# A hybrid attention and MLP block on eight cores: later loads of two key weights, pooling sums in the key sweep, and a new order for the first up tiles

### What does this kernel compute?

```python
h = concat([meta, x], axis=1)                     # 16 + 2048 rows of 1024
z = rmsnorm(h, norm1_g) @ w_in                    # q, k, v, forget logits, u
F = cumsum(log_sigmoid(f_logit + b_f))
a = softmax(q k^T / 8 + F[t] - F[s], s <= t) v    # 8 heads of 64
d[g] = mean of u[g] over the last (2, 4, 8, 16) frames - u[g]
p = (d @ w_pool) * pool_scale                     # 4 groups of 128
h = h + concat([a, p]) @ w_out
up = causal_dwconv(rmsnorm(h, norm2_g) @ w_up, conv_w, conv_b)   # 3 taps
h = h + (silu(gate half of up) * value half of up) @ w_down      # d_ff 2688
out = rmsnorm(h, normf_g)[16:]
```

### What does the change do?

There are three parts.

1. *Key weight loads.* k0 and k1 stay behind the x loads of blocks 1 and 2; k2 and k3 move from blocks 3 and 4 to blocks 4 and 5.
2. *Pooling sums.* `windows` moves on POOL from head 0 of the attention to the key sweep, ahead of the low parts of head 0's keys; its buffers `wsum` move to memory under pair slot c. The high parts of the means are made in head 0 at n = 3 to 6 in place of head 1 at n = 8 to 11, so that POOL's low parts follow in head 0 and `key_lo(2)` comes behind them. The high parts of the pool and out weights in heads 2 and 4 move from n = 8 and 10 to n = 13 and 15.
3. *First up tiles.* On DVE `scale_up(1, 0)` and `scale_up(1, 1)` move ahead, each behind a convolution of step 0, and the splits spread around them. The scaling of tile 1 writes the buffer that the convolution has read, so it waits for `conv_done`. ACT makes the high part of value 3 behind that of the hidden tile.

```diff
@@ -173,2 +173,3 @@
 KEY_SLOTS, KEY_RAW = 10, 4
+KEY_LOADS = [1, 2, 4, 5]
 EARLY_ITEMS = 5
@@ -234,3 +235,3 @@
 
-        WV, (k1_even, K2, slots_c), slots_d = region(
+        WV, (k1_even, K2, slots_c), (_, wsum), slots_d = region(
             2 * 2 * KT * VH * 4,
@@ -239,2 +240,3 @@
                         [pair("slot_c", [P, D], at)]),
+            lambda at: (sb("under_wsum", [P, 3 * L], F32, at), [sb(f"wsum{s}", [P, UN], F32, at) for s in range(2)]),
             lambda at: [pair(f"slot_d{s}", [P, D], at) for s in range(3)])
@@ -260,3 +262,3 @@
 
-        xT, xk, (prob, o_sb, sums, cat32, dd, wsum, run_second) = region(
+        xT, xk, (prob, o_sb, sums, cat32, dd, run_second) = region(
             2 * KT * (META + 4 * P) * 4,
@@ -267,3 +269,2 @@
                         sb("cat32", [P, KT, QN], F32, at), pair("dd", [P, GROUPS, QN], at),
-                        [sb(f"wsum{s}", [P, UN], F32, at) for s in range(2)],
                         [sb(f"run_second{e}", [P, QN], F32, at) for e in range(2)]))
@@ -469,4 +470,4 @@
                 load_x(b, 1)
-                if b < 5:
-                    load_weights(AT["k", b - 1])
+                if b in KEY_LOADS:
+                    load_weights(AT["k", KEY_LOADS.index(b)])
             for x in range(len(KEY_ITEMS)):
@@ -543,16 +544,2 @@
 
-            pool.wait_ge(v_done, ALL_V)
-            for s in range(2):
-                key_rows(s)
-            rows = head_rows(0)[0]
-            for c in range(CHUNKS):
-                pool.wait_ge(khi_done[0], c + 1)
-                cols = chunk_cols(c)
-                nc.gpsimd.tensor_tensor(K1[0][rows, cols], K32[rows, 0, cols], K2[0][rows, cols].bitcast(F32),
-                                        ALU.subtract).then_inc(klo_done, 1)
-                pool.wait_ge(klo_done, c + 1)
-
-            pool.wait_ge(proj_out, PROJ_UNITS)
-            nc.gpsimd.memset(sums[:, :], 1.0).then_inc(sums_set, 1)
-            pool.wait_ge(sums_set, 1)
             steps = 0
@@ -583,6 +570,21 @@
 
-            key_lo(1)
+            pool.wait_ge(v_done, ALL_V)
+            for s in range(2):
+                key_rows(s)
+
+            pool.wait_ge(proj_out, KEY_UNIT)
             for g in range(GROUPS):
                 windows(g)
-            key_lo(2)
+            rows = head_rows(0)[0]
+            for c in range(CHUNKS):
+                pool.wait_ge(khi_done[0], c + 1)
+                cols = chunk_cols(c)
+                nc.gpsimd.tensor_tensor(K1[0][rows, cols], K32[rows, 0, cols], K2[0][rows, cols].bitcast(F32),
+                                        ALU.subtract).then_inc(klo_done, 1)
+                pool.wait_ge(klo_done, c + 1)
+
+            pool.wait_ge(proj_out, PROJ_UNITS)
+            nc.gpsimd.memset(sums[:, :], 1.0).then_inc(sums_set, 1)
+            pool.wait_ge(sums_set, 1)
+            key_lo(1)
             for g in range(GROUPS):
@@ -592,3 +594,3 @@
             pool.wait_ge(dlo_done, GROUPS)
-            for h in range(3, HEADS):
+            for h in range(2, HEADS):
                 key_lo(h)
@@ -625,3 +627,3 @@
 
-                        act.wait_ge(v_done, ALL_V)
+                        act.wait_ge(d_done, GROUPS)
                     elif STAGED < i < STAGED + 4:
@@ -821,6 +823,6 @@
                             copy_o(done)
-                    if h + 1 in OUT_EARLY and n in (8, 10):
-                        split_hi(OUT_EARLY[h + 1][(n - 8) // 2])
-                    if h == 1 and n >= 8 and n < 8 + GROUPS:
-                        g = n - 8
+                    if h + 1 in OUT_EARLY and n in (13, 15):
+                        split_hi(OUT_EARLY[h + 1][(n - 13) // 2])
+                    if h == 0 and 3 <= n < 3 + GROUPS:
+                        g = n - 3
                         act.wait_ge(d_done, g + 1)
@@ -887,3 +889,4 @@
                     nc.scalar.activation(gate8[:, 0, 0:1], ones[:, 0:1], ACT.Sqrt)
-                for i in ahead[1:]:
+                late = 2 if j == 0 else len(ahead)
+                for i in ahead[1:late]:
                     split_hi(i)
@@ -894,2 +897,4 @@
                 nc.scalar.activation(hid[s].hi[:, :], cv[1][s][:, :], ACT.Copy).then_inc(hid_hi, 1)
+                for i in ahead[late:]:
+                    split_hi(i)
             def gains(m):
@@ -1234,2 +1239,5 @@
                 dve.wait_ge(up_done, u + 1)
+                if j == 1:
+
+                    dve.wait_ge(conv_done[w], j)
                 nc.vector.tensor_tensor(up[w][:, :], up_ps[u % 3][:, 0:QN], rstd[:, 0:QN], ALU.mult).then_inc(up_out, 1)
@@ -1259,9 +1267,25 @@
 
+            def product(j):
+                dve.wait_ge(silu_done, j + 1)
+                dve.wait_ge(conv_done[1], j + 1)
+                nc.vector.tensor_tensor(cv[1][j % 2][:, :], cv[0][j % 2][:, :], cv[1][j % 2][:, :], ALU.mult) \
+                    .then_inc(prod_done, 1)
+
             scale_up(0, 0)
             scale_up(0, 1)
-            for i in range(LATE + KT + 1, AT["gate", 0] + AHEAD):
+            split_lo(AT["gate", 2])
+            convolve(0, 0)
+            scale_up(1, 0)
+            split_lo(AT["value", 2])
+            convolve(0, 1)
+            scale_up(1, 1)
+            product(0)
+            for i in step_splits(0)[:1]:
                 split_lo(i)
-            for j in range(FT):
+            hidden_lo(0)
+            for i in step_splits(0)[1:]:
+                split_lo(i)
+            for j in range(1, FT):
                 ahead = step_splits(j)
-                if j:
+                if j > 1:
                     scale_up(j, 0)
@@ -1273,3 +1297,3 @@
                 convolve(j, 0)
-                if 1 <= j < FT - 1:
+                if 1 < j < FT - 1:
                     scale_up(j, 1)
@@ -1279,6 +1303,3 @@
                 convolve(j, 1)
-                dve.wait_ge(silu_done, j + 1)
-                dve.wait_ge(conv_done[1], j + 1)
-                nc.vector.tensor_tensor(cv[1][j % 2][:, :], cv[0][j % 2][:, :], cv[1][j % 2][:, :], ALU.mult) \
-                    .then_inc(prod_done, 1)
+                product(j)
                 for i in ahead[2:]:
```

### Where does the old version spend its time?

The page is one execution under the profiler, slowest core; times in us unless marked ns, Lnnn a source line. Parts: engine busy times, 40 slices in busy tenths (PEclk is TensorE's granted clock), DMA queues, the critical chain, the costliest instruction groups (busy, mean ns, idle before and its releaser), DMA issues.

```text
span 599.5 us, 10587 instructions; the slowest of 8 cores (595.2 to 599.5 us)
## 1 busy us (share of the span) xinstructions
PE 558.4 (93%) x4032; PEld 536.2 (89%) x4032; DVE 425.5 (71%) x777; ACT 317.7 (53%) x605; POOL 74.8 (12%) x61
## 2 busy tenths in 40 slices
PE   1999997899999999998998999997999999999993
PEld 1999996899999999887787888997999999999992
DVE  4795656677374537677868773778788988898875
ACT  6664635674765321276766677673344344434444
POOL 0000000001200001385526330000000000000002
PEclk9999997999999999999999999998899999999998
DMA  8944231430354322110311132655446555555502
GB/s 241 327 120 107 71 96 38 148 128 22 86 142 106 87 69 81 43 36 2 107 36 35 37 95 83 202 186 178 139 153 198 178 177 182 198 182 177 177 1 70
DMA packets 28465, 71.07 MB, mean 119 GB/s; under 512 B 2560, under 2 KB 16000, under 8 KB 27776
## 3 DMA queue, kind: packets, MB, share of 16 engines
q1 hardware_dynamic: 28416, 70.41, 40.0%
HBM read 65.12 MB, written 1.05 MB: 110 GB/s over the span
## 4 chain that ended last, share of the span: by engine, by line
PE 57%; DVE 28%; issue 7%; ACT 6%; DMA 1%; DVEq 0%; SPq 0%; ACTq 0%; POOL 0%; POOLq 0%
PE bank L1309 23%; PE bank L1355 15%; PE bank L1475 8%; DVE cv L1252 7%; DVE slot_d_lo L919 3%; DVE slot_a_lo L919 3%; DVE cv L1246 2%; PE bank L1424 2%; PE bank L1465 2%; PE bank L1466 2%; DVE xT_lo L927 2%; PE bank L1337 2%; ACT slot_d_hi L633 2%; DVE cv L1282 1%; DMA raw<-in_w_q 1%
## 5 line engine op out<-in xcount | busy, mean ns | idle before, releaser
L716 ACT ACTIVATE prob<-bank,gate 128x258 f32<-128x258 f32 (+2 forms) x136 | 62.5, 470 | 51.0 <-PE bank L1466 24.3
L1475 PE MATMUL bank<-prob,V 128*65 128x258 f32 (+2 forms) x272 | 79.1, 374 | 1.5 <-ACT sums L729 1.5
L1355 PE MATMUL bank<-WV_hi,xT_hi 128*128 128x260 f32 x272 | 79.3, 291 | 0.0
L1355 PE MATMUL bank<-WV_hi,xT_lo 128*128 128x260 f32 x272 | 77.7, 286 | 0.0
L1355 PE MATMUL bank<-WV_lo,xT_hi 128*128 128x260 f32 x272 | 77.5, 285 | 0.0
L1309 PE MATMUL bank<-xk_hi,WK_hi 128*128 128x416 f32 (+1 forms) x160 | 56.4, 352 | 0.0
L1309 PE MATMUL bank<-xk_hi,WK_lo 128*128 128x416 f32 (+1 forms) x160 | 55.6, 347 | 0.0
L1309 PE MATMUL bank<-xk_lo,WK_hi 128*128 128x416 f32 (+1 forms) x160 | 55.5, 347 | 0.0
L1465 PE MATMUL bank<-Q,K 128*128 128x258 f32 (+2 forms) x136 | 52.4, 386 | 0.3 <-DVE K L988 0.3
L1355 PEld LDWEIGHTS bank<-WV_hi,xT_hi 128*128 128x128 f32 x272 | 52.2, 192 | 0.2
L1355 PEld LDWEIGHTS bank<-WV_lo,xT_hi 128*128 128x128 f32 x272 | 52.1, 192 | 0.2
(11 more groups left out here) (250 smaller groups left out, 1727.8 us busy)
## 6 DMA issues: line engine op xcount, KB each, us to landing
raw_late<-in_w_gate SPq DMA_DIRECT2D x21, 512.0 KB, 3.6
raw_late<-in_w_value SPq DMA_DIRECT2D x21, 512.0 KB, 4.5
raw_late<-in_w_down SPq DMA_DIRECT2D x21, 512.0 KB, 3.5
x_raw<-in_xb SPq DMA_DIRECT2D x14, 512.0 KB, 5.7
raw<-in_xk SPq DMA_DIRECT2D x32, 208.0 KB, 3.1
K<-K SPq DMA_DIRECT2D x8, 516.0 KB, 4.2
raw_late<-in_w_out SPq DMA_DIRECT2D x5, 512.0 KB, 6.5
raw_first<-in_w_u SPq DMA_DIRECT2D x4, 512.0 KB, 15.0
```

The lines of the kernel that those rows point to most:

```text
L716: nc.scalar.activation(prob[s % PROBS][:, c0:QN], score_ps[s % 3][:, c0:QN], ACT.Exp, scale=SCALE, bias=gate[:, n, h:h + 1]).then_inc(exp_ ...
L1355: mm = nc.tensor.matmul(v_ps[v % 4][:, 0:VH], x.part(a)[:, k, cols], WV.part(c)[:, w0:w0 + VH], start=k == 0 and y == 0, stop=k == KT - 1 ...
L1475: nc.tensor.matmul(o_ps[h % 2][0:VD, c0:QN], V32[:, n, h, :], prob[s % PROBS][:, c0:QN], start=n == 0, stop=True, skip_group_check=True).t ...
```

### How fast was the old version?

| | |
|---|---|
| three runs of the kernel before | 601.93, 603.21, 610.9 us (median 603.21) |
| the profiled execution | 601.49 us, span 599.5 us on its slowest core |
| spans of the eight cores | 595.2 to 599.5 us, mean granted clock 0.984 to 0.990 |
| busy, share of the span | PE 93%, DVE 71%, ACT 53%, POOL 12% |
| stages (us from the start) | projections to 41, value sweep to 155, key sweep to 248, attention to 373, output projection to 402, MLP to 587, last norm to the end |

### What happened to the run time?

Run time went down by 3.1%.

The kernel with the change takes 585.88 us in the median of ten runs (lowest 584.84); the lowest of the kernel before is 601.93. The ratio of the two is 0.969, with a 95% interval of 0.964 to 0.974: faster, by 3.1%. The forecast was 586.5. In part of the executions of nearly every kernel here two or more cores were granted a mean clock of 0.95 or less (in the profile of the first experiment core 1 had 0.81 from 60 to 150 us, and 1.00 from 200 us on); the ratio leaves such executions out, and where a profiled one was of that kind (the first and the third experiment) I read its other cores.

The account below looks back on a forecast made before the run. PE's pauses and slow stretches bound sweeps and attention; DVE and ACT's 8.58 us loop bounds the MLP. Gains 9.3 + 5.9 + 0.5 = 15.7 us give 585.8 from the profiled 601.49, 587.5 from the median 603.21; forecast 586.5, range 583 to 593.5.

Parts of the forecast that it names:

- Part 1, 9.3 us: Value sweep: with k2 and k3 loaded later, PE's pauses of 3.95 and 2.46 us and a 2.9 us slow stretch go.
- count of four moved DMAs: Value sweep: four DMAs of 0.5 MB are moved past one block each, and none is added.
- Part 2, 5.9 us: Attention: moving POOL's sums and the weight splits removes PE's waits for DVE's joins and diagonals; 2.9 to 5.9 us.
- six pauses: Attention: PE's waits for DVE's joined maxima and diagonals, 5.9 us together, all expected to go.
- I cost it at nothing: Attention, ACT's split at n = 15: free as PE runs up to three score banks ahead; otherwise at most 1 us per head.
- Rival D: Key sweep: POOL's sums hold DVE for their whole length, PE pauses 5.9 us plus 2.9 us slow clock; 595.3, chance 0.05.
- Part 3, 0.5 us: MLP start: PE gains 6.8 us, but DVE reaches the second product only 0.5 us earlier; bounds 0 to 0.7 us.
- The pause of 1.5 us before down 1: MLP start: a new PE pause of 1.5 us, following one of some 2 us at value 3.
- The term of 2.8 us for the slow stretch: MLP start: the low-clock stretch behind PE's 4.00 us pause goes with it, some 2.8 us of PE's 6.8.
- B: Rival: the MLP gives PE's 6.8 us in full; 580.2 us, chance 0.04.
- C: Rival: attention collisions only move (592.4) or block 4 or 5 lands late in the value sweep (591); chance 0.21.
- E: Rival: unbroken PE work from 41 us on gets the granted clock cut, costing 15 to 20 us, up to 606.8; chance 0.04.

Follow-up runs that it names:

- e2: Only the new order of DVE's first MLP instructions, with ACT's later split of value 3, on the kernel before; ratio 0.9989.
- e6: Kernel after the change, ACT making two high parts of weights ahead of SiLU from MLP step 1 on; spans 577.5 to 579.9 us.
- e1: Only the moved key weight loads, on the kernel before; no ratio, spans of six cores 587.8 to 590.3 us.
- e3: Only the moved pooling sums and later weight splits, on the kernel before; ratio unclear (0.985), spans of six cores 590.3 to 593.8 us.
- e5: Kernel after the change, with the second weight split of heads 2 and 4 at n = 14 instead of 15; spans 580.5 to 582.7 us.
- e4: Kernel after the change, with the weight splits of heads 2 and 4 back at n = 8 and 10; spans 584.3 to 587.4 us.

### Why was the prediction right, and where it was not?

*What bounds it.* Right: the end follows PE in the sweeps and the attention, and DVE with ACT in the MLP. e2 and e6 show it for the MLP, the first by a gain of PE that is given back, the second by a gain of DVE that is kept; e1 and e3 show it for the sweeps and the attention, where PE's pauses came off the time in full.

*Part 1, 9.3 us.* 9.6 in the profiled pair; e1 gives it alone. The first half of x went out at 78.08, as forecast, and ACT came to it at 84.16 without a wait. That 9.3 and 9.6 lie so close is in part luck of the core: both are of the slowest core of before, and the eight cores of that trace give 7.8 to 10.6, with a median of 8.5. The prediction's count of four moved DMAs is off, since two are moved, k2 and k3; no term hangs on it.

*Part 2, 5.9 us.* 5.7. All six pauses went, as forecast. The step that missed is "I cost it at nothing", for ACT's split at n = 15: the cover of the score banks does not reach the products for the row maxima, which need the key's high part that ACT makes behind the split. It cost 0.74 us in two waits, 0.96 as e5 shows. It lay inside the bound given (at most 1 us per head). Without it part 2 gives 218.79 - 212.16 = 6.6 us (e5), 0.7 more than the six pauses, and where these 0.7 come from no run separates. So 5.7 comes near 5.9 by two misses that nearly cancel, which is luck. The sums in the key sweep cost PE nothing, though the sums' own length was taken as 15.4 us and was 17.25. The rule of the lock (the Trainium skill, SBUF — State Buffer, Who interferes with whom) is borne out by the join, 2.46 us beside head 2's keys and 0.43 apart from them, and e4 brings a join of 2.20 us back with the splits. For the many short sums it makes a small price: DVE's low parts took 0.19 us more each (837 - 650 ns), not the 0.7 us that a whole sum each would make. Rival D, with DVE held for the whole 17 us, is out.

*Part 3, 0.5 us.* 0.8 (0.7 at the second product). DVE's idle time of 1.5 us stood there with 1.43, the pause of 2 us before value 3 with 2.10, and the step stayed at 8.58. The pause of 1.5 us before down 1 did not come after the change: value 3 ran 4.47 us at a clock of 0.62, which filled that place. On the core read of e5 the tile ran at 1.00 and the pause stood there, 1.22 us. The MLP took 180.30 us in both, so which of the two it is makes no difference. The term of 2.8 us for the slow stretch was of one core: it had 0.70 over 10 us, and the other seven cores of the same trace, with 0.83 to 0.85, lost 1.5 to 1.7 us. PE's own saving was thus 5.5 to 5.7 us on most cores rather than 6.8; as the loop of DVE and ACT set the end, this changed nothing in the sum.

*Sum and rivals.* 15.7 against 16.1 us in the profile, 586.5 against 585.9 in time. B falls by e2. C did not happen, though the margins were as narrow as feared, 0.48 and 1.05 us. E did not happen: 346 us from 60 to 406 show a clock of 1.00 on the profiled core, and 60 to 400 do on the other seven, so longer unbroken work alone took nothing. The row that E was built on was misread. The 0.97 of core 0 is no cut in unbroken work but the rest of a slow stretch behind a pause of 2.51 us; from 120.5 to 155 us the core has 1.00. The pause and the window:

```profile
115.50 1.13 PE L1337 MATMUL bank<-x_sq,ones 128*128 128x256 f32 x4 [2.51 <-DVE x_sq L945]
```

```profile
116.50:120.50 4.00, 4.00 (x22) 0.57 0.17 57
```

### What carries over to other kernels?

Before a pause of the busiest engine is counted as time, look at what sets the end behind it: removing the same 4 us pause with its slow stretch was worth 0.7 us while DVE's loop set the pace, and 3.4 once that loop was eased. And before a term is read from one core, look at the others: the slow stretch behind that pause cost the slowest core about twice what it cost the other seven. A load that waits for a buffer stops every load behind it in its queue, so it belongs behind those that are wanted sooner. And when work is moved to keep two engines apart, check what it now stands in front of on its own engine: one place earlier (n = 14) kept the whole gain and lost the new wait.

### What did the runs show of the hardware that was not expected?

The lower clock does not follow from a pause's length alone. All eight cores of the kernel after pause 2.1 us before value 3; all of them show a lower clock behind it (0.63 to 0.81 over the next 4.6 us). In e5 the pause is the same, and five cores keep 1.00 while three do not. Core 1 and then core 4 of e5 (length, busy with matmuls, clock, DMA share, GB/s):

```profile
407.60:412.00 4.40, 3.13 (x24) 1.00 0.38 121
...
407.60:412.00 4.40, 4.40 (x26) 0.64 0.36 119
```

In the kernel before, the clock stayed at 1.00 behind the 2.46 us pause of the earlier trace rows on core 6 and fell to 0.57 over 4 us behind one of 2.51 on core 0. Behind the pause of 4.00 us before value 2 it fell on all eight cores, but one of them lost about twice as much as the rest. What decides it is not settled by these runs.

The other finding is the mutual slowing of POOL's short sums and DVE's low parts, 1.9 us on 15.4 and 0.19 us on each 0.65, which ends with the sums: from 170 us on the low parts take 652 ns again.
